# Routing and experts of a decoder layer in one block, the first two expert pairs' rows selected by one-hot products

## The diff under test

`route` is gone as a block; its code runs at the head of each engine's part of `experts`, with its tiles at other places. For pairs 0 and 1, whose experts are 0 to 3, VectorE makes a one-hot of token by slot directly from the ranks, scaled by each row's RMS factor, and TensorE multiplies the rows in SBUF by it, which gives the turned rows of the pair; ScalarE stores them, scaled by the gain. The lookup of tokens stands behind the first gate-up product. Pairs 2 to 15 are gathered as before. The softmax of the weights comes behind the masks, the running sum over experts is made in five shifted additions, and the count of overflow pairs is read where it is first used.

```diff
+    def sync(self, sp):                               # class Route
...
+        ex.load_down(sp, 2, pair_ids(2), ex.down_in[2], (0,))
+        sp.wait_ge(self.consts_read, 1)
+        ex.load_down(sp, 2, pair_ids(2), ex.down_in[2], (1,))
...
+    def look_up(self, pe):
+        pe.wait_ge(self.oh_done, 1)
+        for k in range(2):
+            for t in range(NT):
+                last = pe.matmul(self.index, self.sa[:, k, t, :], self.pb[:, k, t, :],
+                                 start=(k == 0 and t == 0), stop=(k == 1 and t == NT - 1), skip_group_check=True)
+        last.then_inc(self.ix_done, 1)
+
+    def select(self, pe, k, bank, done):
+        m = self.m
+        pe.wait_ge(self.first_done, k + 1)
+        for c in range(4):
+            for t in range(NT):
+                r = rows(t)
+                x = m.x[:r, t, :].rearrange("n (p c) -> n c p", c=C8)
+                last = pe.matmul(m.bank[bank][:, c * P:(c + 1) * P], x[:, 4 * bank + c, :], self.first[k][:r, t, :],
+                                 start=(t == 0), stop=(t == NT - 1), skip_group_check=True)
+        last.then_inc(done, 1)
...
+        def first_slots(k):
+            dve.tensor_tensor(self.first[k][:].rearrange("p t (e s) -> p t e s", e=2),
+                              across(across(C("iota")[:, 1:SLOT + 1], 1, 2), 1, NT),
+                              over(self.first_rank[:, :, 2 * k:2 * k + 2], SLOT), ALU.is_equal).then_inc(self.ch, 1)
+            link.n += 1
+            dve.wait_ge(self.ch, link.n)
+            dve.tensor_tensor(self.first[k][:], self.first[k][:], over(m.stat[:, 16:16 + NT], P), ALU.mult).then_inc(self.first_done, 1)
+
+        dve.wait_ge(self.rank_done, 1)
+        link(dve.scalar_tensor_tensor(self.first_rank[:], self.counts[:, 0:NT, 0:4], 1.0, both[:, 0:NT, 0:4].bitcast(F32),
+                                      ALU.add, ALU.mult))
+        first_slots(0)
...
-            be = big[:].rearrange("p (e j) -> p e j", e=NE)
-            link(dve.tensor_tensor(be, across(ov, 1, NE), C("before").rearrange("p (e j) -> p e j", e=NE), ALU.mult))
-            link(dve.tensor_reduce(ovb, be, AX.X, ALU.add))
-            link(dve.tensor_tensor(ove, ovb, ov, ALU.add))
+        for i in range(5):
+            here, there = self.sums[i % 2], self.sums[(i + 1) % 2]
+            link(dve.tensor_tensor(there[:, NE:], here[:, NE:], here[:, NE - (1 << i):2 * NE - (1 << i)], ALU.add))
...
+        dve.tensor_tensor(self.pb[:, :, :, NPW:], self.ph[:], ...).then_inc(self.oh_done, 1)
+        first_slots(1)
...
         @block.tensor                                 # experts
         def _(pe):
-            n = count(pe)
...
-            turn_rows(0)
+            R.rank(pe)
+            select_rows(0)
             gate_up(0)
-            turn_rows(1)
+            R.look_up(pe)
+            select_rows(1)
             for k in range(NPAIR):
                 if k < LAST:
                     gate_up(k + 1)
                 if k + 2 < NPAIR:
                     turn_rows(k + 2)
                 down(k)
...
         @block.scalar
         def _(act):
-            n = count(act)
+            def first_rows(k):
+                for j in range(2):
+                    act.wait_ge(xt_done, 2 * k + 1 + j)
+                    for c in range(4):
+                        last = act.activation(B.xt[k][:, 4 * j + c, :], m.bank[j][:, c * P:(c + 1) * P], ACT.Copy,
+                                              scale=m.g_moe[:, 4 * j + c:4 * j + c + 1])
+                    last.then_inc(xt_first, 1)
...
+            R.scalar(act)
+            act.wait_ge(m.rows_stored[0], 48)
+            act.wait_ge(m.rows_stored[1], 32)
+            first_rows(0)
             exps(0)
+            first_rows(1)
...
         stages = (project_in, mix, project_middle,
-                  cross_attend, project_back, route, experts)
+                  cross_attend, project_back, experts)
```

More of the change, by code:

```diff
@@ L2156 @@
 for _n, _w in (("iota", P), ("pairs", NPW), ("key4", NG), ("key8", EPG), ("by64", 8), ("ids", NE), ("evens", NPT - 1),
-               ("ovs", OV), ("ovpairs", NOVP), ("valid", NT), ("token", NT), ("out_row", 2 * NT), ("dump", 1), ("before", NE * NE)):
+               ("ovs", OV), ("ovpairs", NOVP), ("valid", NT), ("token", NT), ("out_row", 2 * NT), ("dump", 1)):
     CONST[_n] = slice(_at, _at + _w)
@@ L2160 @@
 NCONST = _at
[L2163 to L2287, removed]
-            dve.wait_ge(m.rows_stored[0], 48)
-            dve.wait_ge(m.rows_stored[1], 32)
-            for k, o in enumerate((o1, o2)):
-                link(dve.tensor_tensor(mk[:, k].rearrange("p t (g e) -> p t g e", g=NG), over(og, EPG), across(o, 2, NG), ALU.mult))
-            dve.tensor_tensor(both[:, 0:NT], mk[:, 0], mk[:, 1], ALU.add).then_inc(mask_done, 1)
-            dve.wait_ge(rank_done, 1)
-            link(dve.tensor_copy(rk[:], m.bank[1][:, 0:NE * NT].rearrange("p (t e) -> p t e", t=NT)))
-            cnt, ov, ovb, ove = cv[0][:], cv[1][:], cv[2][:], cv[3][:]
-            link(dve.tensor_copy(cnt, m.bank[1][:, NE * NT:NE * (NT + 1)]))
-            b8 = big[:, 0:NE * 8].rearrange("p (e j) -> p e j", e=NE)
-            link(dve.tensor_tensor(b8, over(cnt, 8), across(C("by64"), 1, NE), ALU.is_gt))
-            link(dve.tensor_reduce(ov, b8, AX.X, ALU.add))
-            be = big[:].rearrange("p (e j) -> p e j", e=NE)
-            link(dve.tensor_tensor(be, across(ov, 1, NE), C("before").rearrange("p (e j) -> p e j", e=NE), ALU.mult))
-            link(dve.tensor_reduce(ovb, be, AX.X, ALU.add))
-            link(dve.tensor_tensor(ove, ovb, ov, ALU.add))
-            r, e, ob, q, tau, pair = (v2(k) for k in range(6))
-            each = lambda ap: across(across(ap, 1, NT), 1, 2)
-            for dst, other in ((r, across(rk[:], 1, 2)), (e, each(C("ids"))), (ob, each(ovb))):
-                link(dve.tensor_tensor(tmp[:], mk[:, 0:2], other, ALU.mult))
-                link(dve.tensor_reduce(dst, tmp[:], AX.X, ALU.add))
-            t8 = tmp[:, :, :, 0:8]
-            link(dve.tensor_tensor(t8, over(r, 8), each(C("by64")), ALU.is_ge))
-            link(dve.tensor_reduce(q, t8, AX.X, ALU.add))
-            link(dve.scalar_tensor_tensor(r, q, -float(SLOT), r, ALU.mult, ALU.add))
-            link(dve.tensor_tensor(ob, ob, q, ALU.add))
-            link(dve.scalar_tensor_tensor(ob, ob, NE - 1.0, e, ALU.add, ALU.subtract))
-            link(dve.tensor_scalar(q, q, 1.0, None, ALU.min))
-            link(dve.tensor_tensor(ob, ob, q, ALU.mult))
-            link(dve.tensor_tensor(tau, e, ob, ALU.add))
-            t24 = tmp[:, :, :, 0:NPT - 1]
-            link(dve.tensor_tensor(t24, over(tau, NPT - 1), each(C("evens")), ALU.is_ge))
-            link(dve.tensor_reduce(pair, t24, AX.X, ALU.add))
-            link(dve.scalar_tensor_tensor(tau, pair, -2.0, tau, ALU.mult, ALU.add))
-            link(dve.scalar_tensor_tensor(tau, tau, float(SLOT), r, ALU.mult, ALU.add))
-            dve.tensor_tensor(sa[:], each(C("iota")), over(tau, P), ALU.is_equal).then_inc(oh_done, 1)
-            link(dve.tensor_tensor(ph[:], each(C("pairs")), over(pair, NPW), ALU.is_equal))
-            dve.tensor_tensor(pbt[:], ph[:], across(over(C("token"), NPW), 1, 2), ALU.mult).then_inc(oh_done, 1)
-            dve.tensor_tensor(pbo[:], ph[:], over(C("out_row").rearrange("p (k t) -> p k t", k=2), NPW), ALU.mult).then_inc(oh_done, 1)
-            bo = big[0:1, 0:OV * NE].rearrange("p (j e) -> p j e", j=OV)
-            link(dve.tensor_tensor(bo, across(ove[0:1], 1, OV), over(C("ovs")[0:1], NE), ALU.is_le))
-            eo = big[0:1, 600:600 + OV]
-            link(dve.tensor_reduce(eo, bo, AX.X, ALU.add))
-            link(dve.tensor_scalar(eo, eo, NE - 1.0, None, ALU.min))
-            link(dve.tensor_copy(m.ovexp[0:1, 0:OV], eo))
-            np_ = big[0:1, 640:640 + NOVP]
-            link(dve.tensor_tensor(np_, ove[0:1, NE - 1:NE].to_broadcast([1, NOVP]), C("ovpairs")[0:1], ALU.is_gt))
-            link(dve.tensor_reduce(big[0:1, 660:661], np_, AX.X, ALU.add))
-            link(dve.tensor_copy(m.novp[0:1, 0:1], big[0:1, 660:661]))
-            dve.wait_ge(ix_done, 1)
-            at = m.bank[2][:, 0:NPT]
-            link(dve.tensor_scalar(spare[:], at, 0.0, 8192.0, ALU.is_equal, ALU.mult))
-            dve.scalar_tensor_tensor(m.idx[:], at, -1.0, spare[:], ALU.add, ALU.add).then_inc(indexed, 1)
-            dve.wait_ge(indexed, 1)
-            dve.wait_ge(ix_done, 2)
-            at = m.bank[3][:, 0:NPT]
-            link(dve.tensor_scalar(spare[:], at, 0.0, 8192.0, ALU.is_equal, ALU.mult))
-            link(dve.scalar_tensor_tensor(m.out_row[:], at, -1.0, spare[:], ALU.add, ALU.add))
@@ new lines, with __init__, v, gpsimd @@
+class Route:
+    def __init__(self, nc, m, a):
+        self.m, self.a = m, a
+        low, turn, big, y1 = m.WH + 7664, m.WH + 4608, m.WH + 4864, m.Z + 8192
+        self.e4 = [m.at(f"route_e{k}", low + 40 * k, [NT, 8]) for k in range(6)]
+        self.ones = m.at("ones", low + 240, [P], F32R)
```

(207 more changed lines are left out.)

## The program it belongs to

```python
def one_block(t):                                    # t: 576 x 1024, RMS-normed rows
    lg = (t @ w_rg).astype(F32) + b_rg               # 4 groups
    pg = jax.nn.softmax(lg, axis=-1)
    oh_g = jax.nn.one_hot(jnp.argmax(lg, axis=-1), N_GROUPS)
    p_top = jnp.sum(pg * oh_g, axis=-1)
    le = jnp.einsum('td,gde->tge', t, w_re) + b_re   # 8 experts in each group
    le_sel = jnp.einsum('tge,tg->te', le, oh_g)
    top_v, top_i = lax.top_k(le_sel, 2)
    w2 = jax.nn.softmax(top_v, axis=-1) * p_top[:, None]
    ...
    hid = silu(einsum('td,edf->tef', t, w_eg)) * einsum('td,edf->tef', t, w_eu)   # 1024 -> 256
    return einsum('tef,efd->td', hid * gate[..., None], w_ed)                     # 256 -> 1024
```

## The kernel as it stood

| | |
|---|---|
| median of 3 runs | 1055.97 us (1053.54 to 1056.0) |
| the profiled execution | 1056.65 us, span 1054.8 us |
| PE, DVE, ACT, POOL busy | 83%, 50%, 33%, 13% |
| DMA over the span | 231.86 MB, 220 GB/s |
| mean granted TensorE clock | 0.927 |

### Its profile

One profiled execution on the slowest core, in us unless ns is written; L12 is line 12 of the kernel. 1 busy time (PEld: TensorE's weight loads), 2 busy tenths in 40 slices (PEclk: granted clock), 3 DMA queues, 4 the chain that ended last, 5 costly groups with the idle time before them and its releaser, 6 DMA issues. The chain is left out here.

```text
span 1054.8 us, 14333 instructions
## 1 busy us (share of the span) xinstructions
PE 880.2 (83%) x5710; PEld 623.6 (59%) x5710; DVE 525.9 (50%) x867; ACT 349.7 (33%) x636; POOL 134.7 (13%) x153
## 2 busy tenths in 40 slices
PE   8999999988887876999997788799349997878780
PEld 7888888876665555887786665588323442323230
DVE  5576458825656564546465464542643442223234
ACT  5434223425545544656443343433100110000010
POOL 2000027810000000006023000001011111111000
PEclk9999999999999997999999799899659998989895
DMA  8222042457787649124140364744657999999947
GB/s 279 80 81 80 1 121 98 190 170 264 301 285 274 240 143 367 39 75 166 56 170 15 125 235 162 231 188 190 275 189 311 422 419 420 421 420 422 420 172 277
DMA packets 73239, 231.86 MB, mean 220 GB/s; under 512 B 22353, under 2 KB 22993, under 8 KB 58705
## 3 DMA queue, kind: packets, MB, share of 16 engines
q1 hardware_dynamic: 64048, 220.33, 55.0%
q0 software_dynamic: 4608, 9.45, 2.4%
q10 hardware_dynamic: 4512, 1.12, 0.5%
HBM read 219.47 MB, written 18.74 MB: 226 GB/s over the span
## 5 line engine op out<-in xcount | busy, mean ns | idle before, releaser
L2438 PE MATMUL bank<-gate_up,slot_rows_t 128*64 128x512 f32 x512 | 128.7, 660 | 26.0 <-DMA gate_up<-w_exp_up 24.1
L2438 PEld LDWEIGHTS bank<-gate_up,slot_rows_t 128*64 128x64 f32 x512 | 42.5, 151 | 110.1 <-issue 78.0
L2643 DVE TENSOR_TENSOR slot_rows_t<-bank,g_moe 128x512 f32<-128x512 f32 x32 | 20.7, 686 | 150.6 <-PE bank L2432 150.6
L403 PE MATMUL bank<-in_wh,in_hth 128*128 128x512 f32 x224 | 89.0, 398 | 1.1 <-DVE in_htl L323 1.1
L405 PE MATMUL bank<-in_wh,in_htl 128*128 128x512 f32 x224 | 87.4, 390 | 0.0
L404 PE MATMUL bank<-in_wl,in_hth 128*128 128x512 f32 x224 | 87.3, 390 | 0.0
L1410 PE MATMUL bank<-mid_wh,mid_hth 128*128 128x512 f32 x160 | 63.7, 398 | 5.5 <-DVE mid_wl L1576 5.5
L2452 PE MATMUL bank<-down,hidden_t 128*64 128x512 f32 x256 | 58.5, 597 | 8.4 <-issue 7.3
L2596 ACT ACTIVATE swish<-bank 128x256 f32<-128x256 f32 x16 | 6.1, 384 | 176.7 <-PE bank L2438 176.7
L1411 PE MATMUL bank<-mid_wl,mid_hth 128*128 128x512 f32 x160 | 63.0, 394 | 0.0
L1413 PE MATMUL bank<-mid_wh,mid_htl 128*128 128x512 f32 x128 | 50.4, 394 | 0.0
(11 more groups left out here) (365 smaller groups left out, 1849.4 us busy)
## 6 DMA issues: line engine op xcount, KB each, us to landing
gate_up<-w_exp_gate SPq DMA_DIRECT2D x32, 1024.0 KB, 22.3
gate_up<-w_exp_up SPq DMA_DIRECT2D x32, 1024.0 KB, 24.9
down<-w_exp_down SPq DMA_DIRECT2D x32, 1024.0 KB, 23.1
in_w<-w_in SPq DMA_DIRECT2D x6, 2048.0 KB, 8.2
k_part<-cache_win_k SPq DMA_DIRECT2D x24, 512.0 KB, 5.3
v_part<-cache_win_v SPq DMA_DIRECT2D x24, 512.0 KB, 5.8
k_part<-cache_win_k SPq DMA_DIRECT2D x8, 1024.0 KB, 9.6
v_part<-cache_win_v SPq DMA_DIRECT2D x8, 1024.0 KB, 8.5
```

What stands on the lines that cost most here:

```text
L403: pe.matmul(o, hi, wh[b % 2][:, c, :], start=(c == 0), stop=False)
L2438: last = pe.matmul(bank[64 * h:64 * h + 64, :], B.xt[k % 2][:, c, 64 * h:64 * h + 64], B.gu[k % 3][h][:, :, c, :], start=(c == 0), stop=(c ...
```

## Forecast, written ahead of the run

The expert stage was taken as bound by how early its weight stream restarts, then by the stream; the second gate-up product ending at 798 instead of 805 saves 7 to 8 us, giving 1048 us, from 1043 to 1054.

## On the chip

Change in run time: +1.7%.

The kernel after takes 1073.6 us (median of 4 runs, 1069.17 to 1077.58) against 1055.21 us before (median of 4 runs as well): ratio 1.0174, 95% interval 1.0129 to 1.0219. It is slower by 18 us. The profiled execution took 1076.98 us, its span is 1075.2 us against 1054.8.

The account below looks back on a forecast made before the run.

Parts of the forecast that it names:

- the end follows the second gate-up product: Expert stage: after the second gate-up product the DMA stays full until the last pairs, so ending it earlier moves the end equally.
- the 40 products of a pair take 12 to 13 us the first time and 8.6 the second: Selections on TensorE: 0.21 us a product, twice that at half clock; first selection partly at half clock, second at full.
- the forecast gain: At the kernel's end: the second gate-up product ends 7 to 8 us earlier, and that much reaches the end.
- TensorE would be at full clock in the second selection: Second selection, before the second gate-up: 40 products priced at full clock, 8.6 us.
- strongest counter-case: TensorE at 0.50 clock through both selections, gate-ups 9.78 us each, second ending near 817; about 1068 us; slower given 0.07.
- The sum: From ranks to second gate-up: first gate-up runs near 773 to 780, second 791 to 798, against an end at 805.
- The small terms: Around the selections: one-hots ready near 759.3, evictions 1 to 1.1 us, lookup 1.3 us.

## Looking back

### Why the prediction was wrong, and what the runs showed in place of it

**Main cause.** The kernel is slower because the two one-hot selections (the products that pick a pair's rows) hold TensorE for 47.5 us (23.89 + 23.63) ahead of the second gate-up product, and that product's end releases the weight stream. The first selection took the place of lookup, gather and turning at no loss (the first gate-up product starts at 785.31 us, 786.03 before); the second stands where a turning of 1.2 us stood. So the second product's end moved from 805.04 us to 829.07, and the span grew by 20.4 us. With the products cut to one tile of tokens in five, and every wait and the whole order kept, the kernel took 1038.17 us, 1.6% below the kernel before (ratio 0.9788 to 0.9884). With pair 1 gathered from DRAM again, under the first gate-up product, it took 1048.51 us.

**That the end follows the second gate-up product: right.** The forecast had the weight stream, and with it the end, wait for that product. In six profiled kernels, from the stage's first DMA issue to the issue that waits for that product, and from there to the end of the span:

| kernel | stage start to second gate-up's end | from there to the end |
|---|---|---|
| before | 57.5 us | 249.8 us |
| after | 80.1 us | 246.1 us |
| selection over one tile of five | 39.0 us | 250.6 us |
| only pair 0 selected, pair 1 gathered | 55.0 us | 247.4 us |
| both pairs selected with one load | 54.7 us | 247.9 us |
| neighbouring elements | 60.1 us | 245.0 us |

The first column moves by 41 us, the second by less than 6. The gate of the stream was read rightly; the price of what was put in front of it was not.

**That the 40 products of a pair take 12 to 13 us the first time and 8.6 the second: wrong, and this is the step that failed.** They took 23.89 and 23.63. Two things were in it, the count and the stride; the third point says what sets the pace.

- *The count.* The price came from a group of 24 records of 128x128 fp32 products, 5.1 us, read as 0.21 us for a product. The program makes 12 products there: 4 for each of 3 chunks. An fp32 product is two records, so a pair's 40 products are 80 records. At 0.21 us a record they make 16.8 us a pair, and by an estimate with the other terms as measured the second product would have ended about 815 us (760.1 + 16.8 + 1.3 + 9.1 + 1.1 + 16.8 + 1.3 + 8.6), 10 us behind the kernel before. This slip alone takes away the forecast gain: a kernel whose 80 records a pair took 0.24 and 0.15 us each, since they loaded neighbouring elements, came out level with the one before (1054.93 us, ratio 0.9982 to 1.0032). The Trainium skill, "FP8 and Floating Point Precision", section "TensorE Precision Notes", says that true fp32 takes four passes through the array; the traces list two records for a product, and the time is best priced by those.
- *The stride.* A record took 0.30 us, not 0.21. The group of 24 loads neighbouring elements (192 ns a load) and ran at a granted clock of 1.00; the selection's stationary operand is every eighth element of a row, and a record of it took 0.25 to 0.30 us at either clock. With neighbouring elements and nothing else changed, the median load fell from 335 to 192 ns (333 while the clock stood at 0.50), both selections together from 47.5 to 31.0 us, and the kernel from 1073.6 to 1054.93 us. Neighbouring elements gain that at the full clock (40 records in 6.0 us); at 0.50 they took 11.1 us where the strided took 11.8 to 12.1. The Trainium skill, "SBUF — State Buffer", section "Door 1: The DMA port swizzle", notes lines of 16 bytes in SBUF and a penalty for each access that goes to a new line; the trace agrees for these products at the full clock, with 335 ns against 192, but a transposing product loaded the same strided rows in 188 ns, which that rule alone does not give. The Trainium skill's page "TensorE: Matmul & The Clock Gate", section "LDWEIGHTS (loading the stationary operand)", makes the load's time depend on the number of columns alone; here 128 columns took either time, so the measurement decides.
- *What sets the pace.* With one load for both pairs, 80 records of 256 columns took 25.5 us, 0.32 us each, where 160 of 128 took 47.5; the kernel took 1051.96 us, no different from before (ratio 0.9949 to 1.0005). At a granted clock of 1.00 those records took 0.30 us each, so there the strided load sets the pace and not the columns; at 0.50 they took 0.45.

**That TensorE would be at full clock in the second selection: wrong, but not what cost the time.** The first selection ran at 0.50 (the lower of the clock's two levels) all through, where the forecast had it partly at full. The second began at 1.00, and the clock fell to 0.50 about 4 us into it, with TensorE busy throughout. Its first 40 records, with that start at 1.00, took 11.8 us (795.48 to 807.28), as long as its last 40 at 0.50 (807.28 to 819.14). The forecast's strongest counter-case, 0.50 through both selections with 17 us each and 1068 us, had the clock nearly right but came near the measured time by luck: it doubled a price that was half of the true one in count, and the clock has next to no part in the price of these strided records (16 of them took 4.19 us at 0.50, 4.05 at 1.00). The clock did cost some in the gate-ups, 9.10 and 8.61 us in place of the 7.09 forecast.

**The sum.** The second product ended 31 us later than the forecast 798: 11.4 from the first selection (23.9 against 12.5), 15.0 from the second (23.6 against 8.6), 3.5 from the two gate-ups, 0.8 from the start.

**The small terms: right.** Selection began at 760.1 (forecast 759.3), the eviction and what follows it took 1.3 us (1.0), the lookup 1.1 to 1.3 (1.3).

What stays open: the four runs of the kernel after lie in two groups, near 1070 and near 1077 us, with mean clocks of 0.925 to 0.926 and 0.916 to 0.919, and the median lies between them. The profiled one is of the slower group, and no trace of the faster shows where it saves its 7 us. Part of such spreads arises ahead of the change: the six profiled executions reached this stage between 742.0 and 750.1 us, with the same code in the stages ahead of it. Why the clock fell during the second selection is open too.

### What to carry to other kernels

Before a row of the profile prices a product, count that row's products in the program: an fp32 product may be listed as two records, each with its own load. Look at the loads of short products too, and at the clock under which a price was read: here every eighth element as the stationary operand took 335 ns a load where neighbouring ones took 192 at the full clock, and a strided load with 256 columns behind it cost no more than one with 128 at the full clock (0.30 us), but half as much again at 0.50 (0.45). So load the operand that lies in a row or is reused, and give each load more columns. And where one event releases a stream, price all that is moved in front of that event: a gather that runs under another product can cost TensorE 1.2 us, where the products that replace it cost 23.6.
